# Cached pages of a paged attention step laid on 64 partitions, two tokens on each, instead of on 128

### What is the reference?

```python
past = cache_k[layer, page_table[:, :own * ppb]]          # 16 blocks of 2 pages of 128 tokens
kmean = jnp.mean(past.reshape(DB, own, MOBA_BLOCK, N_HEADS, HEAD_DIM), axis=2)
gate = jnp.einsum('bhtd,bhnd->bhtn', qh, kmean)           # rank the 16 blocks
_, sel = lax.top_k(gate, n_sel)                           # 3 blocks for each head and token
s_sel = jnp.einsum('bhcd,bhcnkd->bhcnk', qc, k_sel) * SCALE + bias_tab[h_ix, t5_bucket(rel_s)]
p = jax.nn.softmax(jnp.concatenate([s_sel, s_own], axis=-1), axis=-1)
out = p_sel @ v_sel + p_own @ v_own
# t5_bucket(rel) is 31 for every cached token but those of the last page
```

### Which lines change?

A page's DMA now puts tokens 2p and 2p+1 on partition p, 4 KB on each of 64 partitions. The first page of a block goes to partitions 0 to 63, the second to 64 to 127, and the ring's second index, once the page, is now the one of the two tokens. Keys, values and scores keep their sizes. Since every consumer sums over tokens, only the position bias of the last page has to follow the new order: it now sits in two of the four row groups and 64 columns, and the other two groups take the far bias there. The constants have one column more (`old`).

```diff
+        part["old"][p, 0] = 1.0 if g < QUADS // 2 else 0.0
...
-            c32[bucket(P + t - key), o + t * P + key] = 1.0
+            at = key // 64 * 64 + key % PPB * 32 + key // PPB % 32
+            c32[bucket(P + t - key), o + t * P + at] = 1.0
...
-        lastr = sb("lastr", [P, 32])
+        lastr = sb("lastr", [P, 64])
...
-        near_last = cmps[:, 0:P].rearrange("p (g n) -> p g n", g=QUADS)
+        near_last = cmps[:, 0:3 * 64].rearrange("p (g n) -> p g n", g=3)
...
                 for pg in range(PPB):
-                    sp.dma_start(ring[:, slot, pg, :], cache[bass.ds(phys[pg], 1), :, :].rearrange("a p n -> (a p) n"))\
+                    sp.dma_start(ring[64 * pg:64 * pg + 64, slot, :, :],
+                                 cache[bass.ds(phys[pg], 1), :, :].rearrange("a (p s) n -> (a p) s n", s=PPB))\
                       .then_inc(landed[slot], 16)
...
-                dve.tensor_tensor(near_last, bank(4, P, P, P).rearrange("p (g n) -> p g n", g=QUADS),
-                                  own_quad[:, :, None].to_broadcast([P, QUADS, 32]), ALU.mult).then_inc(last_raw, 1)
+                dve.tensor_tensor(near_last[:, 0:2, :], bank(4, P, P, P).rearrange("p (g n) -> p g n", g=2),
+                                  own_quad[:, 2:4, None].to_broadcast([P, 2, 64]), ALU.mult)
+                dve.wait_ge(bias_ev, 3)
+                dve.tensor_scalar(near_last[:, 2, :], ones[:, 0:64], farr[:, 0:1], old, ALU.mult, ALU.mult)\
+                   .then_inc(last_raw, 1)
...
-                lo, mid, hi = 512 * half, 512 * half + (480 if half else 512), 512 * half + 512
+                lo, mid, hi = 512 * half, 512 * half + (448 if half else 512), 512 * half + 512
```

More of the change, by code:

```diff
@@ L63 @@
 for _name, _n in (("ident", P), ("inv_count", NG * 16), ("flip", P), ("fold", HT), ("same", P), ("cross", P),
-                  ("head", NH), ("token", DT), ("quad", QUADS), ("lower", BLOCKS * BLOCKS), ("others", 1),
+                  ("head", NH), ("token", DT), ("quad", QUADS), ("lower", BLOCKS * BLOCKS), ("others", 1), ("old", 1),
                   ("qmask", CUTS * 2 * QUADS)):
@@ L169, in decoder_step @@
         fold_rows, same, cross = const("fold"), const("same"), const("cross")
-        own_head, own_token, own_quad, others = const("head"), const("token"), const("quad"), const("others")
+        own_head, own_token, own_quad, others, old = (const("head"), const("token"), const("quad"), const("others"),
+                                                      const("old"))
         qmask = const("qmask").rearrange("p (c r) -> p c r", c=CUTS)
```

### Where does the old version spend its time?

One profiled execution on the slowest core, in us unless ns is written; L12 is line 12 of the kernel. 1 busy time (PEld: TensorE's weight loads), 2 busy tenths in 40 slices (PEclk: granted clock), 3 DMA queues, 4 the chain that ended last, 5 costly groups with the idle time before them and its releaser, 6 DMA issues.

```text
span 902.0 us, 20195 instructions
## 1 busy us (share of the span) xinstructions
PE 841.3 (93%) x7634; PEld 592.8 (66%) x7634; DVE 441.7 (49%) x845; ACT 338.1 (37%) x701; POOL 293.3 (33%) x191
## 2 busy tenths in 40 slices
PE   5899999998999699999999999999999999999664
PEld 4577776666766266666666666666766666677553
DVE  2643222774776965575574564565564332013211
ACT  4133223886124646145145145154154254331110
POOL 0330003956221634244243343343333344440000
PEclk9699999999999699999999999999999999999988
DMA  9942236694999879999999999999999797779995
GB/s 294 326 153 94 94 106 256 194 343 147 323 299 308 284 260 333 303 310 333 304 301 341 300 322 322 298 314 329 301 318 373 247 333 257 235 251 349 399 397 213
DMA packets 167825, 254.02 MB, mean 282 GB/s; under 512 B 10454, under 2 KB 69419, under 8 KB 167755
## 3 DMA queue, kind: packets, MB, share of 16 engines
q1 hardware_dynamic: 166995, 250.66, 81.9%
q0 software_dynamic: 768, 2.51, 0.7%
HBM read 248.56 MB, written 4.75 MB: 281 GB/s over the span
## 4 chain that ended last, share of the span: by engine, by line
PE 82%; DVE 6%; DMA 3%; issue 3%; ACT 3%; SPq 3%; POOL 0%; DVEq 0%; ACTq 0%
PE PS L1523 78%; DMA W<-in_cache_v_dram 2%; SPq L501 2%; DMA mixT<-in_x_prompt_dram 1%; DVE W L1308 1%; DVE xT L1376 1%; PE PS L1872 1%; PE PS L1746 1%; PE PS L2055 1%; DVE mixT L1248 1%; DVE hT L1087 1%; SPq L496 1%; ACT mixT L878 1%; DVE mixT L1245 0%; DVE stat L1250 0%
## 5 line engine op out<-in xcount | busy, mean ns | idle before, releaser
L691 POOL TENSOR_TENSOR W_split<-W,W_split 128x1024 fp32r<-128x1024 f32 x72 | 172.8, 2399 | 289.0 <-ACT W_split L851 133.9
L1523 PE MATMUL PS<-gT_split,W_split 128*128 128x512 f32 x576 | 197.9, 404 | 1.2 <-DVE xT L1376 0.5
L1308 DVE STREAM_TRANSPOSE W<-rwT 128x512 f32<-128x512 f32 x256 | 162.7, 682 | 39.1 <-PE PS L1523 30.5
L1523 PE MATMUL PS<-rwT_split,W_split 128*128 128x512 f32 x512 | 174.9, 405 | 0.0
L1523 PE MATMUL PS<-hT_split,W_split 128*128 128x512 f32 x416 | 162.0, 399 | 0.5 <-ACT mixT L924 0.5
L1523 PEld LDWEIGHTS PS<-gT_split,W_split 128*128 128x128 f32 x576 | 108.1, 188 | 50.5 <-issue 14.8
L1523 PEld LDWEIGHTS PS<-rwT_split,W_split 128*128 128x128 f32 x512 | 97.1, 190 | 34.3 <-issue 14.8
L1523 PE MATMUL PS<-kT_split,W_split 128*128 128x512 f32 x256 | 100.0, 391 | 0.0
L851 ACT ACTIVATE W_split<-W 128x1024 fp32r<-128x1024 f32 x32 | 33.9, 1059 | 168.9 <-DMA W<-in_w_up_dram 168.8
L1376 DVE SCALAR_TENSOR_TENSOR xT<-PS,mods,xT 128x512 f32<-128x512 f32 x64 | 47.3, 742 | 97.0 <-PE PS L1523 96.8
L1523 PEld LDWEIGHTS PS<-hT_split,W_split 128*128 128x128 f32 x416 | 79.3, 191 | 16.7 <-issue 1.6
(11 more groups left out here) (276 smaller groups left out, 966.5 us busy)
## 6 DMA issues: line engine op xcount, KB each, us to landing
rwT<-in_cache_k_dram SPq DMA_DIRECT2D x256, 256.0 KB, 4.2
W<-in_cache_v_dram SPq DMA_DIRECT2D x256, 256.0 KB, 3.9
W<-in_w_ada_dram SPq DMA_DIRECT2D x12, 2048.0 KB, 10.8
W<-in_w_up_dram SPq DMA_DIRECT2D x32, 512.0 KB, 5.6
W<-in_w_down_dram SPq DMA_DIRECT2D x32, 512.0 KB, 5.5
W<-in_w_down_dram SPq DMA_DIRECT2D x5, 2048.0 KB, 17.3
W<-in_w_in_dram SPq DMA_DIRECT2D x3, 2048.0 KB, 7.9
rwT<-in_w_up_dram SPq DMA_DIRECT2D x3, 2048.0 KB, 11.4
```

Source lines behind the costliest of these rows:

```text
L691: pool.tensor_tensor(rows_part(RAW, q, W_split), rows_part(RAW, q), rows_part(HIGH, q, W_split), ALU.subtract).then_inc(w_low, 1)
L1308: dve.transpose(ktb[u % 2][:, :, g, :], k_ring[:, j % SLOTS, pg, :]).then_inc(kt_ev, 1)
L1523: return pe.matmul(out, lhsT, rhs, start=start, stop=stop, **kw)
```

### How fast was the old version?

| | |
|---|---|
| time, median of 3 | 897.68 us |
| profiled execution, its own time | 903.88 us |
| its span | 902.0 us |
| mean granted TensorE clock | 0.976 |
| TensorE busy | 841.3 us (93%) |
| TensorE weight load busy | 592.8 us (66%) |
| VectorE busy | 441.7 us (49%) |
| ScalarE busy | 338.1 us (37%) |
| GpSimd busy | 293.3 us (33%) |
| moved by DMA | 254.02 MB in 167825 packets, mean 282 GB/s |
| hardware DMA queue's packets | 81.9% of 16 engines' span |
| chain that ended last | PE 82%, DVE 6%, DMA 3%, SPq 3% |

### What was expected?

TensorE was taken to bound the kernel while cached pages stream. Of near 13 us removable at the start of the value work, 2 us were taken, with no change elsewhere: 896 us, range 886 to 915.

### Faster or slower?

The edit cost 15.9% of the run time.

The changed kernel took 1053.14 us in the median of four runs (1040.10 to 1058.31), beside 899.87 us for the kernel before on the same chip. The ratio is 1.159, with a 95% interval of 1.153 to 1.165; it rests on the runs of 1040.10 and 1048.81 us, the two others being disturbed ones. The prediction was 896 us with a range of 886 to 915.

The account below looks back on a forecast made before the run.

Parts of the forecast that it names:

- TensorE bounds the middle of the kernel, so a faster page cannot help there: While cached pages stream, 370 to 580 us: TensorE busy 69.85 of every 70 us, so pages landing sooner shorten nothing.
- The two pages of a block follow each other at once and together fill all partitions: Page loads: a block's two pages together fill all partitions, so slower writing was less likely than no effect, not remote.
- this rival: Page rounds: 64-partition pages at 250 GB/s, rest at 330; round 80 us instead of 66.8, end near 975; slower chance 0.30.
- The price of a slower page is the time that its bytes take: Page rounds: slower writing priced by bytes alone, 67 + 13 = 80 us a round for about 21.1 MB.
- Larger pieces can hardly carry more: Start of the value work: 2 KB pieces already reach 397 to 400 GB/s in single slices, so 4 KB hardly helps.
- Fewer pieces could ease the issue, worth 2 us: Start of the value work: half as many pieces could ease stalled page issues; 2 us taken of 13 us.
- The additions on VectorE are worth zero: One added 64-column operation in the opening and 32 score-copy columns moved per sequence, both counted as zero.

### Why was the prediction wrong?

**The main cause.** Each page's transfer goes to one half of the partitions, 0 to 63 or 64 to 127, and such transfers run at about 230 to 250 GB/s although all 16 DMA engines are busy; the kernel before moved about 315. With nothing changed but which 64 partitions a page takes, every other one instead of one half, the kernel took 922.39 us (1.024 of the kernel before). Two more kernels take the pages in the order in which they lie and read no page numbers. With a block's two pages in one transfer over all 128 partitions, in the same layout and the same 4 KB pieces, the kernel took 899.20 us (0.999); with the same pages, in the same order, as one transfer for each half it took 1034.54 us (1.148). From 400 to 720 us the changed kernel moved 247 GB/s at a DMA share of 1.07, where the kernel before moved 315 at 0.95, and the work of a round of 66.8 us took 84.5.

The Trainium skill, "SBUF — State Buffer", section "Door 1: The DMA port swizzle (why `[64,N]` ≈ `[32,N]`)", says that partitions 0 to 63 reach only 8 of the 16 ports through which DMA enters, as do 64 to 127, and gives 196 GB/s for one transfer of 1 MiB to 64 partitions against 328 for one to 128. The runs here agree in kind: 231 GB/s against 307 where the pages start, in a stream of 256 KB pages with some weight pieces between them. No run here counts ports.

**Step by step.**

- *TensorE bounds the middle of the kernel, so a faster page cannot help there.* This held for the kernel before. Its trace also had the DMA engines 95% busy there; the change made each byte of a page dearer for them, and they became the bound.
- *The two pages of a block follow each other at once and together fill all partitions, so a slow half is less likely than no effect.* This is the step that failed. It took two transfers, each to its own half, for one transfer to both. They are not: the pair of kernels of 899.20 and 1034.54 us differs only in this, by 135 us, and with both halves always in line the rate stayed at 231 to 251 GB/s. That the halves are served one after the other is the likely reading; no trace here shows the engines page by page. The Trainium skill, "SBUF — State Buffer", section "Can I just issue two DMAs to hit both halves?", answers its own question with no and gives a gain of 6% for two concurrent transfers over one; the rate here agrees that they don't add up.
- *If pages ran at 250 GB/s and the rest at 330, a round would take 80 us and the kernel 975 us.* The mechanism of this rival was right and its price too small, by some 65 us against the profiled 1040.10 us. First the rate: a round took 84.5 us, and with the rest at 330 GB/s that leaves 71.5 us for its 16.8 MB of pages, an estimate of 235 GB/s, near the 231 measured where the pages start. Second, the rival counted rounds only, but the opening slowed too: the wait that ends in the first value matmuls began at 315.39 us in the chain instead of 294.66. Of 138 us that the chain had lost by the start of its last long stretch of TensorE work (891.73 us against 753.67), four rounds in the middle cost 340.7 - 267.1 = 74 us, the stretch before that wait 21, and the other stretches with pages the rest.
- *The price of a slower page is the time that its bytes take.* Of 136.3 us of longer span, 81.7 are idle time of TensorE and 54.6 are longer busy time, which rose from 841.3 to 895.9 us with the same 7634 matmuls; the rival's sum had no term for it. Where the DMA engines set the pace it may have cost nothing of its own; no run tells. Part of it is the clock: TensorE idled 2.23 us for a value page up to 640.04 us, and from 643 to 646.5 us its granted clock was 0.50, the level of 1.2 GHz; in 80 us windows from 380 to 780 us it lay between 0.91 and 0.98, where it had been 1.00. And 29.2 of the 54.6 us are in the 512 value matmuls (74.5 to 103.7 us): four that the next page keeps waiting take 1.05 us by themselves, eight in a row 1.06.
- *Larger pieces can hardly carry more.* Right for the time, not quite for the DMA engines. With 2 KB pieces on the same halves the kernel took 1035.38 us (1.147), about 1% less than the change with its 4 KB. With 4 KB pieces over all partitions, two pages in one transfer, it was level with the kernel before, where TensorE is the bound; but the same 315 GB/s took a DMA share of 0.90 instead of 0.95. Whether the size of the pieces or of the transfers gave that is open.
- *Fewer pieces could ease the issue, worth 2 us.* Wrong in sign. A page issue takes 469 ns instead of 333, and the longest 8148 ns, in a stretch where the DMA engines are full. With the pages on the even and the odd partitions this is what seems to remain: 922.39 us (1.024), and 974.77 us (1.081) when each of the 64 rows is also two pieces and an issue takes 605 ns. From 400 to 720 us the issuing queue waits 4.3 us for an engine in the first of these and not at all in the second, where it waited 39.8 us before. That the queue is the bound there is read from these traces and not tested by itself.
- *The additions on VectorE are worth zero.* VectorE's busy time went from 441.7 to 439.5 us, and the kernel with this same layout and whole transfers was level with the kernel before; nothing speaks against it. Its transposes of pages number 256, one for each key page, beside 512 page loads.

### What carries over to other kernels?

Judge a transfer by which partitions it alone reaches: two transfers of 64 neighbouring partitions each, one behind the other, are not one of 128 (1034.54 us against 899.20). If a tile must have 64 partitions, every other partition can cost far less than one half (here 1.024 against 1.159), though the issue of each transfer should be counted as well. And where the DMA engines are 95% busy, a dearer byte soon lies on the critical path, even if TensorE's row is full.

### What was not expected of the hardware?

- Every other partition behaves nearly like all of them: 308 GB/s for pages on 64 spread partitions, 247 for the same pieces on 64 neighbouring ones, both from 400 to 720 us.
- The time of an issue followed its shape and not its bytes: in the median 333 ns for 128 rows of 2 KB and equally for 128 rows of 4 KB, 469 to 480 for 64 rows of 4 KB, and 599 to 605 for 64 rows of two pieces. Half as many rows cost more to issue, not less.
- Transfers with a slow destination hold up the others in their line: weight pieces of unchanged shape landed in 12.0 us instead of 5.6. That counts their wait behind the pages; whether their own bytes moved more slowly is not shown.
